# Conditioning projection of a decoder block: parts two and three summed on VectorE, then over partitions by one matmul group each

### Which function is being tuned?

```python
D_MODEL = 1024; SEQ = 256; BATCH = 1
def reference(x, c, ada_w, ada_b, norm1_g, w_in, ...):
    h = x                                                    # (1, 256, 1024) float32
    c_act = jax.nn.silu(c)                                   # (1, 1024)
    ...
        mod = (c_act @ ada_w[layer] + ada_b[layer])[:, None, :]     # ada_w: 1024 x 6144
        sh1, sc1, gt1, sh2, sc2, gt2 = jnp.split(mod, 6, axis=-1)
        n = rms_norm(h, norm1_g[layer]) * (1.0 + sc1) + sh1
        mix = token_mixer(n, w_in[layer], ...)               # NSA heads, mLSTM heads, merge gates
        h = h + (1.0 + gt1) * mix
        n = rms_norm(h, norm2_g[layer]) * (1.0 + sc2) + sh2
        h = h + (1.0 + gt2) * moe_ffn(n, ...)                # top 4 of 32 experts
    return rms_norm(h, final_g)
```

### Which lines change?

Parts two and three leave TensorE's chunk matmuls. VectorE multiplies each chunk, where it lies in the ring, with the activated condition of its rows (`ccol`, one value per partition) and adds the chunk before, so that the 8th slot of a part holds the sum of eight; at `mod` TensorE sums it over the partitions with a stationary tile of ones. A slot is free when the next chunk has been added. Two semaphores of the small transposes become one.

```diff
             elif item[0] == "ada":
-                n_ada += 1
-                freed[item] = (ada_chunk, n_ada)
+                _, p, k = item
+                n_ada += p == 0
+                if p == 0:
+                    freed[item] = (ada_chunk, n_ada)
+                elif k < KD - 1:
+                    freed[item] = (ada_summed, KD * (p - 1) + k + 2)
+                else:
+                    freed[item] = (ada_chunk, KD + p)
...
             def ada(item):
                 _, p, k = item
-                if p == 0 and k == 0:
+                if p:
+                    return
+                if k == 0:
                     pe.wait_ge(crep_done, 1)
...
+            def ada_over_partitions(p):
+                if p == 1:
+                    pe.wait_ge(params_done, 1)
+                else:
+                    pe.wait_ge(mod_done, 2)
+                pe.wait_ge(ada_summed, KD * p)
+                for j in range(4):
+                    last = mm(OB[1][32 * j:32 * j + 32, :], ones[:, 0:32],
+                              ring[:, loads[("ada", p, KD - 1)][0], j * 512:(j + 1) * 512],
+                              start=True, stop=True, tile_position=(0, 32 * j), skip_group_check=True)
+                last.then_inc(ada_chunk, 1)
...
+                elif kind == "mod" and item[1]:
+                    ada_over_partitions(item[1])
...
                 elif kind == "mod":
                     p = item[1]
-                    dve.wait_ge(ada_chunk, KD * (p + 1))
+                    dve.wait_ge(ada_chunk, KD + p)
...
+                elif kind == "ada" and item[1]:
+                    _, p, k = item
+                    arrive(dve, item)
+                    chunk = ring[:, loads[item][0], :]
+                    if k == 0:
+                        ts_(chunk, chunk, ccol[:, k:k + 1], None, ALU.mult).then_inc(ada_summed, 1)
+                    else:
+                        dve.wait_ge(ada_summed, KD * (p - 1) + k)
+                        stt_(chunk, chunk, ccol[:, k:k + 1], ring[:, loads[("ada", p, k - 1)][0], :],
+                             ALU.mult, ALU.add).then_inc(ada_summed, 1)
```

More of the change, by code:

```diff
@@ L302, in hybrid_block @@
         ada_chunk = sem("ada_chunk")
+        ada_summed = sem("ada_summed")
         mix_chunk = sem("mix_chunk")
@@ L307, in hybrid_block @@
         c_in = sem("c_in")
-        turned_c = sem("turned_c")
+        params_turned = sem("params_turned")
         params_done = sem("params_done")
@@ L326, in hybrid_block @@
         var_ml, std_ml = sem("var_ml"), sem("std_ml")
-        turned_small = sem("turned_small")
         small_copied = sem("small_copied")
@@ L703, in small_rows @@
                 pe.wait_ge(c_in, 16 * 3)
-                tr(SC[0][:, 0:3 * KD], craw[0:3 * KD, :], ident[0:3 * KD, 0:3 * KD]).then_inc(turned_c, 1)
+                tr(SC[0][:, 0:3 * KD], craw[0:3 * KD, :], ident[0:3 * KD, 0:3 * KD]).then_inc(params_turned, 1)
             def params():
@@ L712, in params @@
                 tr(OB[1][:, 96:104], cwraw[0:8, P:2 * P], ident[0:8, 0:8])
-                tr(OB[1][:, 104:108], ngraw[0:MH, :], ident[0:MH, 0:MH]).then_inc(turned_small, 1)
+                tr(OB[1][:, 104:108], ngraw[0:MH, :], ident[0:MH, 0:MH]).then_inc(params_turned, 1)
             def ada(item):
                 _, p, k = item
-                if p == 0 and k == 0:
+                if p:
+                    return
+                if k == 0:
                     pe.wait_ge(crep_done, 1)
[L719 to L724, removed]
                 arrive(pe, item)
-                bank = OB[min(p, 1)]
                 for j in range(4):
-                    last = mm(bank[32 * j:32 * j + 32, :], crep[:, k, :],
+                    last = mm(OB[0][32 * j:32 * j + 32, :], crep[:, k, :],
                               ring[:, loads[item][0], j * 512:(j + 1) * 512],
                               start=(k == 0), stop=(k == KD - 1), tile_position=(0, 32 * j), skip_group_check=True)
+                last.then_inc(ada_chunk, 1)
[9 more added lines that the diff above has]
+                              start=True, stop=True, tile_position=(0, 32 * j), skip_group_check=True)
                 last.then_inc(ada_chunk, 1)
@@ L1427, in _ @@
                 if kind == "small":
-                    dve.wait_ge(turned_c, 1)
+                    dve.wait_ge(params_turned, 1)
                     cp(cols, SC[0][:, 0:3 * KD]).then_inc(small_copied, 1)
@@ L1435, in _ @@
                 elif kind == "params":
-                    dve.wait_ge(turned_small, 1)
+                    dve.wait_ge(params_turned, 2)
                     link(cp(peT.rearrange("p v i -> p (v i)"), OB[1][:, 16:16 + 2 * LT]))
```

### What did one profiled run look like?

One profiled execution on the slowest core, in us unless ns is written; L12 is line 12 of the kernel. 1 busy time (PEld: TensorE's weight loads), 2 busy tenths in 40 slices (PEclk: granted clock), 3 DMA queues, 4 the chain that ended last, 5 costly groups with the idle time before them and its releaser, 6 DMA issues.

```text
span 1445.3 us, 17579 instructions
## 1 busy us (share of the span) xinstructions
PE 1329.6 (92%) x6216; PEld 578.9 (40%) x6217; DVE 314.3 (22%) x722; ACT 214.3 (15%) x396; POOL 14.6 (1%) x41
## 2 busy tenths in 40 slices
PE   4999999996999799997997999799799989979996
PEld 1887677752333233332332333233233323323332
DVE  1154221334112121121211122111112111212213
ACT  2022221102111111111111111111111101101111
POOL 3000000000000000000000000000000000000000
PEclk9999999996899899998999999999999999989998
DMA  9995444434899958399999999999999999999450
GB/s 341 296 377 175 149 143 178 175 125 184 335 406 418 400 202 320 148 404 366 400 415 407 390 401 414 399 406 418 400 409 415 416 396 411 418 395 406 184 233 29
DMA packets 108211, 466.24 MB, mean 323 GB/s; under 512 B 15652, under 2 KB 35240, under 8 KB 72232
## 3 DMA queue, kind: packets, MB, share of 16 engines
q1 hardware_dynamic: 107128, 462.49, 81.7%
q0 software_dynamic: 496, 1.26, 0.3%
q10 hardware_dynamic: 480, 0.79, 0.2%
HBM read 463.47 MB, written 1.05 MB: 321 GB/s over the span
## 4 chain that ended last, share of the span: by engine, by line
PE 91%; issue 5%; DMA 2%; DVE 1%; ACT 1%; SPq 0%; DVEq 0%; ACTq 0%
PE SC L1135 35%; PE PJ L1174 17%; PE PJ L672 8%; PE SC L1096 5%; PE PJ L1081 4%; PE PT L1105 3%; PE PJ L678 2%; PE OB L1105 2%; PE PJ L930 2%; PE PJ L1089 2%; DMA stage<-in_ada_w_dram 2%; PE OB L728 1%; PE SC L848 1%; PE PJ L1159 1%; PE OB L953 1%
## 5 line engine op out<-in xcount | busy, mean ns | idle before, releaser
L1135 PE MATMUL SC<-stage 128*64 128x512 f32 x2240 | 514.2, 612 | 68.9 <-issue 66.4
L1135 PEld LDWEIGHTS SC<-stage 128*64 128x64 f32 x2240 | 175.1, 141 | 402.5 <-issue 402.5
L1174 PE MATMUL PJ<-stage 128*64 128x512 f32 x1120 | 250.8, 601 | 0.0
L1772 DVE TENSOR_SCALAR stage<-SC 128x512 f32<-128x512 f32 x35 | 24.2, 692 | 665.1 <-PE SC L1135 665.1
L1174 PEld LDWEIGHTS PJ<-stage 128*64 128x64 f32 x1120 | 77.8, 138 | 171.4 <-issue 171.4
L672 PE MATMUL PJ<-nT,stage 128*128 128x256 f32 x512 | 116.0, 386 | 2.2 <-DVE nT L1487 2.2
L672 PEld LDWEIGHTS PJ<-nT,stage 128*128 128x128 f32 x512 | 97.2, 192 | 24.0 <-issue 11.1
L1389 ACT ACTIVATE stage<-stage 128x512 f32<-128x512 f32 x35 | 22.0, 630 | 477.7 <-DVE stage L1772 477.7
L1081 PE MATMUL PJ<-ntok,stage 128*64 128x512 f32 x288 | 75.0, 604 | 0.1
L1096 PE MATMUL SC<-stage 32*64 32x512 f32 x288 | 73.0, 626 | 0.0
L1395 ACT ACTIVATE stage<-PJ 128x512 f32<-128x512 f32 x35 | 20.9, 597 | 294.7 <-PE PJ L1174 294.7
(11 more groups left out here) (316 smaller groups left out, 765.3 us busy)
## 6 DMA issues: line engine op xcount, KB each, us to landing
stage<-in_exp_w_dram SPq DMA_DIRECT2D x384, 1024.0 KB, 10.3
stage<-in_ada_w_dram SPq DMA_DIRECT2D x24, 1024.0 KB, 10.8
stage<-in_w_in_dram SPq DMA_DIRECT2D x19, 1024.0 KB, 9.8
stage<-in_w_out_dram SPq DMA_DIRECT2D x4, 1024.0 KB, 4.9
stage<-in_w_in_dram SPq DMA_DIRECT2D x8, 256.0 KB, 5.1
stage<-in_w_up_nsa_dram SPq DMA_DIRECT2D x1, 2048.0 KB, 9.1
stage<-in_w_up_ml_dram SPq DMA_DIRECT2D x1, 2048.0 KB, 7.8
xres<-in_x_dram SPq DMA_DIRECT2D x1, 1024.0 KB, 16.1
```

What stands on the lines that cost most here:

```text
L1135: last = mm(bank[64 * half:64 * half + 64, :], xgT[:, k % 4, k // 4, :], weights(k, q * D + half * HD, q * D + (half + 1) * HD), start=Fal ...
L1174: last = mm(YB[64 * half:64 * half + 64, :], actT[:, k % 4, k // 4, :], weights(ch, (k % 2) * D + half * HD, (k % 2) * D + (half + 1) * HD ...
```

### How long did it take before?

| what | value |
|---|---|
| measured, median of 3 runs (lowest to highest) | 1445.03 us (1443.22 to 1447.81) |
| span of the profiled execution | 1445.3 us |
| TensorE, VectorE, ScalarE busy in the span | 1329.6, 314.3, 214.3 us |
| TensorE busy, 80 to 268 us | 188.0 of 188 us, granted clock 1.00 |
| VectorE busy, 80 to 100 us; 140 to 180 us | 13.43 of 20 us; 10.22 of 40 us |
| the five VectorE instructions after an mLSTM head (L1640 to L1644), mean each | 159, 161, 162, 166, 424 ns |
| the weight loads of TensorE, waits on DMA, 80 to 275 us | none in the list of waits |
| chain that ended last | TensorE 91%, issue 5%, DMA 2%, VectorE 1% |

### Did it help?

Slower: a run takes 2.2% more time than it did.

The changed kernel takes 1476.7 us (median of 4 runs, 1474.59 to 1478.89); the kernel before took 1446.42 us beside it. The ratio is 1.0218, 95% interval 1.0194 to 1.0242. The forecast was 1448.0 us, range 1441 to 1454.

What follows compares the result with a forecast made beforehand. The prediction took TensorE as the bound between 80 and 275 us. Saving 14 us and losing 6.8, 3.6 and 6.5 us in waits gave +2.9 us, so 1448.0 us, range 1441 to 1454.

Steps and rivals of the forecast that it cites:

- nothing behind the stretch gives it back: the mixer's end shifts the experts' start: Behind the changed stretch: no time is regained, since the experts start when the mixer ends; no separate size given.
- The sum ahead of the loop: Before the loop over the experts: -14 + 6.8 + 3.6 + 6.5 = +2.9 us.
- the clock: After the new 6.8 us gap: a fall of TensorE's granted clock would add some us, outside the sum.
- What TensorE saves: TensorE between 80 and 275 us: sixteen chunks go, two equal-sized groups come, 1.00 us a chunk, 14 us off the path.
- What VectorE costs: VectorE: 16 operations of 2048 columns, estimated at 2.3 us each, 37 us in all.
- Among the heads: Where heads are computed: VectorE's 4.5 us of work plus 2.3 us ends within the next projection's 7.17 us.
- The waits in front of the summing groups: TensorE waits for VectorE's last chunk: 6.8 us idle after part two, 3.6 us after part three.
- The convolution stretch: Early wide projections: two chunks, 4.6 us, precede the compressed scores against 2.1 us of slack; 6.5 us lost.
- The rival of the prediction: Early stretch absorbs its 4.6 us in waits the projections cover, about 1439 us; faster by over 0.3% had chance 0.12.

### Why was the prediction wrong?

The kernel became 30 us slower at the median (27.5 us in the profiled executions) where 3 us were forecast. **The main cause lies outside the change: 18.9 of the 27.5 us are lost in the loop over the experts, whose code and data the change does not touch. The change shortened TensorE's program in front of the loop by 224 instructions, and how long TensorE pauses in the loop depends on where the loop's code lies.** Two runs show it. The changed kernel with 224 harmless instructions put into TensorE's early idle time took 1453.9 us instead of 1476.7. The kernel before, with nothing of the change and only 32 harmless instructions added, which gives the loop the same place in blocks of 256 instructions as the change does, took 1465.7 us instead of 1445.7, its loop 1118.9 us instead of 1100.3, against 1119.2 us in the changed kernel.

- **The step that failed** was "nothing behind the stretch gives it back: the mixer's end shifts the experts' start". It took the loop as a block of fixed length that only begins later. Its length went from 1100.3 to 1119.2 us. In seven of the eight turns of four experts TensorE pauses at the second expert, and these seven pauses grew from 12.0 to 29.5 us, 17.5 us of the 18.9. No engine or transfer is named for them. With the 224 instructions put back they make 11.4 us, and with the 32 instructions added to the kernel before 28.8 us.
- **Why the pause differs so much** is argued, not shown. A turn holds, for every expert, a copy of the block for further rows, and TensorE jumps over it where it isn't needed. By the count of the built programs, at 256 instructions to a block of 16 KB, the second expert's own code is landed on 71 instructions ahead of the end of a block before the change, and 39 ahead of it after. From the end of the expert before to the end of the pause the traces give about the same time: before, 2.57 us of matmuls and 1.86 us of pause, 4.43 us; after, 4.13 us, all of it pause; with the 224 instructions put back 2.57 and 1.30 us, 3.87 us; with the 32 added to the kernel before 3.77 us, all pause. So it looks as if the next code comes some 4 us after the landing, and work covers a part of that only where enough of the block is left. The third and fourth expert fit: their code is landed on with 244 and 161 instructions left before the change (212 and 129 after), and neither kernel has a pause there. What doesn't fit so simply is that TensorE stops after about 10 of the expert's 64 passes, with nearly 50 of the 71 instructions still ahead in the block; why it doesn't get to the block's end is open.
- The Trainium skill, "Runtime: NRT & Kernel Launch", section "Instruction fetch mechanics", says that code comes in 16 KiB blocks of 256 instructions. The packets of 16 KB on the instruction queue beside the pauses agree. The same section says that a taken branch to a place outside the current window of two blocks forces a transfer before the engine goes on. The traces bear that out only in part: by the count, the jump to the second expert's code lands in the block right behind the one it leaves, with the short pause and with the long one, while the jump to the third expert's code leaves a whole block out (before the change, from instruction 4578 to 4876) and TensorE's passes go on without a pause. Which transfer the pause waits for, and whether it is one or two, wasn't tried by itself.
- **The sum ahead of the loop** was forecast as +2.9 us and was +8.6 us. Its mis-sized term is the clock, which the prediction named only as a possible extra of some us and left out of the sum. After the waits in the convolution stretch and before the first summing group the granted clock stood at 0.50 from 102 to 111 us and from 170 to 180 us. An estimate from the rows makes the clock cost about 9.4 us: two projections of 7.17 us took 9.58 and 8.57 us (3.8 us), the compressed scores 3.5 instead of 1.9 us (1.6 us), the two groups 1.3 us more than at full clock, and the two halves of the upward projection 1.0 and 1.7 us more. Two other terms were off the other way. The waits were forecast as 16.9 us in all and came as 14.2 us (TensorE's listed waits from 80 us to the loop went from 10.7 to 24.9 us), and the saving came as about 15.4 instead of 14 us. Together, -15.4 + 14.2 + 9.4 makes 8.2 of the 8.6 us. With the loop's place restored the kernel took 1453.9 us, 5.9 us above the forecast. That it was not some 4 us more is luck, since these two errors hid a part of the clock.
- **What TensorE saves** was forecast as 1.00 us for a chunk, 14 us in all. It was a little better: where nothing waits, two projections stand 12.7 us apart (142.7 and 155.5 us) where they stood 13.9 us apart, 1.1 us for a chunk.
- **What VectorE costs** was forecast as 2.3 us for a chunk and came as 2.34 us. Among the heads it is hidden, as forecast.
- **The waits in front of the summing groups** were forecast as 6.8 and 3.6 us and came as 6.90 and 3.65 us. Moving the groups to later places, on top of the changed kernel with the loop's place restored, brought it from 1453.9 to 1443.8 us, 10.1 us less.
- **The convolution stretch** was forecast to lose 6.5 us in waits, mainly before the compressed keys and scores. TensorE waited there, but less: 0.80 and 2.58 us, and 0.27 us at the first head's transposes, 3.65 us together. The lower clock behind these waits added about 4 us (2.4 us in the fourth wide projection and 1.6 us in the scores), so that the stretch lost some 7.7 us, more than forecast, with little over half of the forecast waits. With the first three chunks put back on TensorE as well the kernel took 1440.1 us, 3.7 us less.
- The rival of the prediction, a faster kernel at 1439 us by early waits that are covered, did not occur. Nor do the prediction's own terms give that time: with nothing lost in the early stretch, -14 + 6.8 + 3.6 leads from 1445.0 to 1441.4 us.

### What carries over to other kernels?

A change that adds or removes instructions ahead of a loop with branches moves the loop's code; when a loop that was not touched becomes slower and its idle time is put down to "issue" with a packet of the instruction queue beside it, pad the program back to its old place in idle time and compare again, before anything is blamed on the change. The same holds for gains: here 32 instructions that do nothing useful cost 19 us in the loop, and taking such instructions out again would look like a gain of that size. Work moved to a second engine should be asked for by the first one only after that engine's next free stretch: here the same two summing groups cost 10 us one or two items too early, by the waits and by the lower clock behind them. With them moved, the loop's place kept and the three chunks of the crowded stretch left on TensorE, the idea is worth a ratio of 0.9963 (0.9937 to 0.9988), under half a per cent.

### What was not expected of the hardware?

- 32 instructions in TensorE's idle time near the start made the kernel before the change 1.5% slower (1465.7 against 1445.7 us), through seven pauses of 3.77 to 4.54 instead of 0.97 to 2.43 us, each at the second of four experts.
- Each turn of the loop over the experts but the first begins with a pause of TensorE of 7.4 to 7.9 us, in every kernel of this study. In the kernel before, the transfers of the experts run at 416 to 432 GB/s through such a pause; these are two of its microseconds (columns as in the stretches above):

```profile
657.00:659.00 2.00, 0.00 (x0) 0.00 (x0) 0.00 (x0) 0.52 (x1) 0.00 (x0) 1.00 1.04 432
```

- Two short waits were enough for the lower clock. In the changed kernel TensorE was idle for 0.80 us until 99.96 us and for 2.58 us until 103.28 us. The clock stood at 0.96 from 101 to 101.5 us, within the second wait, at 0.50 from 101.5 us on, and stayed there until 111.5 us, although TensorE was busy for 7.72 of the 9 us from 102 us on.
- One wait of 1.71 us at the same place of the program left the clock at 1.00 in the kernel before and was followed by 0.50 in the changed kernel, and the 64 passes behind it took 14.05 and 15.74 us.
